# One 512-column matmul for high and low tokens in the second group's blocks

## The chip, the cores and the metric

The kernel runs on one core of a Trainium2 chip. The metric is the device time of one execution in microseconds, the median of several runs.

## The reference

Two layers of a streaming encoder trunk. 512 prompt tokens and 8 x 16 tokens of running streams (640 in all, model width 1024) pass through the same weights. Cut to its frame, one layer is:

```
def half_ffn(x, norms, w_gu, w_down):
    h = rms_norm(x, norms[0])
    g, u = jnp.split(h @ w_gu, 2, axis=-1)
    return x + 0.5 * rms_norm((jax.nn.silu(g) * u) @ w_down, norms[1])

x = half_ffn(x, norm_ffn1, ffn1_w_gate_up, ffn1_w_down)        # hidden width 2816
m, st = token_mixer(rms_norm(x, norm_mix[0]), past, w_in, w_out, ...)
x = x + rms_norm(m, norm_mix[1])
x = half_ffn(x, norm_ffn2, ffn2_w_gate_up, ffn2_w_down)
```

`token_mixer` projects with `w_in` (2888 columns), runs three groups of heads on the result (sparse attention over the top keys of an indexer, a gated linear recurrence in chunks of 64 with carried state, a causal depthwise convolution of 31 taps), joins them to 1024 columns and projects with `w_out`. All arithmetic is float32.

## The kernel before

Channels lie on partitions and tokens on the free axis. The tokens are two groups: A has 384, B ("the second group") 256. For each group every stage runs by itself: first FFN (`f1a`, `f1b`), input projection (`pa`, `pb`), output projection (`oa`, `ob`), second FFN (`f2a`, `f2b`). One list of 668 blocks fixes the order: per layer `f1a`, the first 10 blocks of `f1b`, `pa`, the rest of `f1b`, `oa`, `pb`, the first 60 blocks of `f2a`, `ob`, the rest of `f2a`, `f2b`.

A block makes 128 output channels for a group's tokens. Its kinds are `g` and `u` (gate and up), `d` (down), `p` (input projection) and `o` (output projection). An FFN runs in three chunks of 8, 8 and 6 hidden tiles: a chunk is that many pairs of `g` and `u` blocks and then eight `d` blocks, whose k-steps are the chunk's hidden tiles; the `d` sums of the chunks are added in `g.y`. All other blocks have eight k-steps.

Float32 products are made of float32r parts. A weight block comes by DMA into `stage` (two tiles, each of two blocks; line 300). ScalarE (ACT) rounds it to a high part (`split_hi`, line 314) and VectorE (DVE) subtracts that to get the low part (`split_lo`, line 321), three blocks ahead, in a ring of three. The tokens too are kept as a high and a low part: `v[:, 0]` and `v[:, 1]` of `hr` (normed input) or `hid` (hidden values), 2048 elements apart. Each k-step is three matmuls into the block's PSUM bank, one of three in turn: high weight by high tokens, high weight by low tokens, low weight by high tokens (lines 1728 to 1730). Each loads its weight tile again.

DVE evicts a block (lines 1844 to 1867): `g` and `p` times the norm's factor, `u` times silu of `g`, `o` and the first chunk's `d` by a copy, later `d` by adding to `g.y`. ACT takes silu (1764), rounds the hidden value (1767) and squares the last sums for the next norm (1775); DVE makes the hidden value's low part (1823).

All engines run their instructions in this block order, and waits on semaphores are by count: `used` (PE is done with a block), `evac` (its bank is free), `w_hi` and `w_lo` (the weight parts are there), `hid_ready`. In a block PE waits for `w_lo` of this block and `evac` of three before; ACT waits for `used`, splits the weights of three blocks later and then does the block's own work; DVE waits for `used`, evicts, does what is hidden beside the block, and splits. Hidden beside blocks are the norms' `Lead` parts (15 ticks), and the `Mixer` of a group, which has one tick per block: the mixer of A lies beside `pa` and `f1b` from its 11th block on. Its recurrence has seven levels two ticks apart: PE's `level` (line 927) waits at line 920 for `scored`, which DVE raises after `fold` (1446 to 1470) and `keep` (1477, 1486) of the level before; `take` (1428, 1436) picks the top keys on DVE in the same ticks. At its end `MixLead` makes `hr_a` for `oa` in three ticks: ACT's high parts (498), DVE's low parts (505), after `o_copied` (ACT 1201).

Of the kernel before, what the change touches and what calls it, by code (L numbers as in the profile page):

```python
# [21 lines left out]
ALU = mybir.AluOpType  # L22
ACT = mybir.ActivationFunctionType
# [77 lines left out]
def build(nc, ins, outs):  # L101
    stack = ExitStack()
    with stack:
# [5 lines left out]
        def sem(name):  # L109

            if name not in sems:
                sems[name] = stack.enter_context(nc.semaphore(name))
            return sems[name]
# [22 lines left out]
        B = Group("b", 256, 384, (3, 4))  # L136
# [16 lines left out]
        sg = sb("sg", [128, 2, A.n])  # L153
        sq_x = sb("sq_x", [128, 2, A.n])
# [17 lines left out]
        ps = stack.enter_context(nc.psum_tensor("ps", [128, 8, 512], F32))  # L172
# [40 lines left out]


        w_in = [sem(f"w_in{j}") for j in range(2)]
        w_hi, w_lo, used, evac = (sem(n) for n in ("w_hi", "w_lo", "used", "evac"))
        silu, hid_hi, hid_ready = (sem(n) for n in ("ffn_silu", "ffn_hid_hi", "ffn_hid_ready"))

        F, P, O = "ffn", "proj", "outp"
        tiles, blocks, runs = [], [], []  # L220
# [44 lines left out]
        stages = {}  # L265
# [43 lines left out]
        def split_hi(act, n):  # L309

            if n < n_blocks:
                b = blocks[n]
                act.wait_ge(w_in[b.tile % 2], landed[b.tile])
                act.activation(split_of(b, 0), raw_of(b), ACT.Copy).then_inc(w_hi, 1)  # L314
# [1289 lines left out]
        for l in range(DEPTH):  # L1604
            f1a, f1b, pa, pb, oa, ob, f2a, f2b = (
                stages[name, l] for name in ("f1a", "f1b", "pa", "pb", "oa", "ob", "f2a", "f2b"))
# [46 lines left out]
        def second(st, b):  # L1653
            return b is st.blocks[1] and opens(st, st.blocks[0])

        STORED = 16 * 2 * KD

        with nc.Block() as block:
# [32 lines left out]
            @block.tensor  # L1691
            def _(pe):
                pe.wait_ge(ident_in, 16)
                pe.wait_ge(zeroed, 1)

                def table_row(h):

                    if h == 0:
                        pe.wait_ge(const_in, 80)
                    elif h >= 2:  # L1700
                        pe.wait_ge(table_ready, h - 1)
                    for c in range(2):
                        r = slice(64 * c, 64 * c + 32)
                        mm = pe.matmul(ps[:, 4 + 2 * (h % 2) + c, 0:HREL], t_rel[r, h:h + 1].to_broadcast([32, 128]),
                                       t_hot[r], start=True, stop=True)
                    mm.then_inc(table_mm, 1)

                for st, mine in runs:
                    g = st.group
                    for b in mine:  # L1710
                        if b.b == 0:
                            for tick in EARLY:
                                st.lead.pe(pe, tick)
                        pe.wait_ge(w_lo, b.b + 1)
                        if b.b >= 3:
                            pe.wait_ge(evac, b.b - 2)
                        v = g.hid if b.kind == "d" else g.hr
                        if b.kind == "d" and b.opens:
                            pe.wait_ge(hid_ready, b.hid + b.nk - 2)
                        hi, lo = split_of(b, 0), split_of(b, 1)  # L1720
                        out = ps[:, b.b % 3, 0:g.n]
                        for n in range(b.nk):
                            k = MIX_ORDER[n] if b.kind == "o" else n
                            if b is st.blocks[0]:
                                pe.wait_ge(*st.lead.split.at(n + 1))
                            if b.kind == "d" and b.opens and k >= b.nk - 2:
                                pe.wait_ge(hid_ready, b.hid + k + 1)
                            pe.matmul(out, hi[:, k], v[:, 0, k], start=(n == 0), stop=False)  # L1728
                            pe.matmul(out, hi[:, k], v[:, 1, k], start=False, stop=False)  # L1729
                            mm = pe.matmul(out, lo[:, k], v[:, 0, k], start=False, stop=(n == b.nk - 1))  # L1730
                        mm.then_inc(used, 1)
                        if opens(st, b):
                            st.lead.pe(pe, 12)
                        if second(st, b):
                            st.lead.pe(pe, 14)
                        if 20 <= b.b < 28:
                            table_row(b.b - 20)
                        for part, tick in beside(b):
                            part.pe(pe, tick)
                for tick in EARLY:  # L1740
                    last_b.pe(pe, tick)

            @block.scalar
            def _(act):
# [3 lines left out]
                for st, mine in runs:  # L1748
                    g = st.group
                    for b in mine:  # L1750
# [5 lines left out]
                        if opens(st, b):  # L1756
                            st.lead.act(act, 12)
                        act.wait_ge(used, b.b + 1)
                        split_hi(act, b.b + 3)
                        if opens(st, b):  # L1760
                            st.lead.act(act, 14)
# [53 lines left out]
            def _(dve):  # L1815
                dve.wait_ge(par_first, 16)
                l0, l1 = t_lbe[:, 0:2], t_lbe[:, 2:4]
                late_lo = None

                def hidden_lo(b, g):  # L1820

# [6 lines left out]
                for st, mine in runs:  # L1828
                    g = st.group
                    for b in mine:  # L1830
# [10 lines left out]
                        dve.wait_ge(used, b.b + 1)  # L1841
                        if b.b:
                            dve.wait_ge(evac, b.b)
                        src = ps[:, b.b % 3, 0:g.n]
                        if b is st.blocks[0] and st.kind != O:
                            dve.wait_ge(*st.lead.rs_done.at(1))
                        if b.kind == "g":
                            dve.tensor_tensor(sg[:, 0, 0:g.n], src, g.rs[:], ALU.mult).then_inc(evac, 1)
                            if late_lo is not None:
                                hidden_lo(late_lo, g)  # L1850
                                late_lo = None
                        elif b.kind == "u":
                            dve.wait_ge(silu, b.hid + 1)
                            if b.hid:
                                dve.wait_ge(hid_ready, b.hid)
                            dve.tensor_tensor(sg[:, 1, 0:g.n], sg[:, 0, 0:g.n], src, ALU.mult).then_inc(evac, 1)  # L1856
                            if b.last:
                                dve.wait_ge(evac, b.b + 1)
                                hidden_lo(b, g)
                            else:  # L1860
                                late_lo = b
                        elif b.kind == "p":
                            dve.tensor_tensor(g.proj[:, b.at], src, g.rs[:], ALU.mult).then_inc(evac, 1)
                        elif b.kind == "o" or b.first:
                            dve.tensor_copy(g.y[:, b.at], src).then_inc(evac, 1)
                        else:
                            dve.tensor_tensor(g.y[:, b.at], g.y[:, b.at], src, ALU.add).then_inc(evac, 1)
# [165 lines left out]
```

## Time and profile before

| | us |
|---|---|
| median of 3 runs | 2802.74 (2801.02 to 2803.62) |
| the profiled execution: its own time | 2806.7 |
| its span, first to last instruction | 2804.9 |
| PE busy in it | 2699.3 |
| DVE, ACT, POOL busy | 1759.0, 1433.6, 518.8 |

PE is TensorE's matmuls, PEld its weight loads (beside the matmuls), POOL is GpSimd and SP the queue that issues the DMAs. Matmuls overlap in the pipeline, so the time of one is longer than the distance between two starts. The mean granted TensorE clock is 0.99 of full speed.

### The profile page before, as it was taken

Reading aid. Unit: us, or ns where it says so; the run is one execution under the profiler, and the core shown is the slowest. Engines: PE = TensorE matmul, PEld = TensorE weight load, DVE = VectorE, ACT = ScalarE, POOL = GpSimd, SP = SyncE. Lnnn points to the kernel's source line nnn. Section 1 sums busy time; section 2 is a strip of 40 time slices with the busy share of each in tenths; the row PEclk is TensorE's granted clock in tenths of the full one; section 3 lists DMA queues with packets and bytes.
Section 4 is the critical chain, followed back from the end, with each engine's and each line's share of the span. In section 5 each row is a group of like instructions: output and inputs, shape, how many; then the busy total and the mean of one; then the engine's idle time right before and its main releaser. Section 6 shows DMA issues by size and latency. Waiting matters only on the chain.

```text
span 2804.9 us, 46888 instructions
## 1 busy us (share of the span) xinstructions
PE 2699.3 (96%) x18660; PEld 2572.8 (92%) x18660; DVE 1759.0 (63%) x2823; ACT 1433.6 (51%) x2339; POOL 518.8 (18%) x483
## 2 busy tenths in 40 slices
PE   8999999999998999999999999989999999999998
PEld 8999899888988998999999999988898899889998
DVE  5444659865788453585654446697567875436765
ACT  5433547466555563464443335465665555544543
POOL 1000217311213320120010001362121133102000
PEclk9999999999999999999999999999999999999999
DMA  4343333343543343345543333333534434433654
GB/s 173 112 160 123 132 132 123 124 165 131 176 125 106 131 152 111 122 153 170 176 141 130 120 122 134 132 124 126 171 135 165 124 106 137 148 100 118 203 181 136
DMA packets 107737, 389.33 MB, mean 139 GB/s; under 512 B 19776, under 2 KB 42240, under 8 KB 76800
## 3 DMA queue, kind: packets, MB, share of 16 engines
q1 hardware_dynamic: 106480, 383.65, 40.8%
q8 instruction: 149, 2.44, 0.3%
q10 hardware_dynamic: 1040, 2.69, 0.3%
q14 instruction: 68, 0.56, 0.1%
HBM read 376.10 MB, written 10.19 MB: 138 GB/s over the span
## 4 chain that ended last, share of the span: by engine, by line
PE 80%; DVE 9%; ACT 5%; issue 3%; POOL 2%; DMA 1%; SPq 0%; DVEq 0%; POOLq 0%; ACTq 0%
PE ps L1728 24%; PE ps L1730 23%; PE ps L1729 23%; DVE wr L321 3%; POOL proj_a L1279 2%; ACT wr L314 1%; DVE shared L1428 1%; DVE shared L1436 1%; PE ps L1068 1%; PE ps L927 1%; ACT L1764 1%; PE ps L1080 1%; PE ps L823 1%; ACT L1184 1%; PE ps L1093 1%
## 5 line engine op out<-in xcount | busy, mean ns | idle before, releaser
L314 ACT ACTIVATE wr<-stage 128x1024 fp32r<-128x1024 f32 (+1 forms) x668 | 693.1, 1038 | 1173.1 <-PE ps L1730 1144.8
L321 DVE TENSOR_TENSOR wr<-stage,wr 128x1024 fp32r<-128x1024 f32 (+1 forms) x668 | 830.8, 1244 | 171.3 <-ACT wr L314 164.4
L1728 PE MATMUL ps<-hr_a,wr 128*128 128x384 f32 x1904 | 649.4, 341 | 20.1 <-DMA cst<-in_consts 13.6
L1730 PE MATMUL ps<-hr_a,wr 128*128 128x384 f32 x1904 | 638.7, 335 | 0.0
L1729 PE MATMUL ps<-hr_a,wr 128*128 128x384 f32 x1904 | 638.5, 335 | 0.0
L1728 PE MATMUL ps<-hr_b,wr 128*128 128x256 f32 x1904 | 553.4, 291 | 13.5 <-DVE wr L321 11.6
L1729 PE MATMUL ps<-hr_b,wr 128*128 128x256 f32 x1904 | 542.5, 285 | 0.0
L1730 PE MATMUL ps<-hr_b,wr 128*128 128x256 f32 x1904 | 542.2, 285 | 0.0
L1728 PEld LDWEIGHTS ps<-hr_a,wr 128*128 128x128 f32 x1904 | 359.0, 189 | 38.5 <-DMA cst<-in_consts 13.6
L1728 PEld LDWEIGHTS ps<-hr_b,wr 128*128 128x128 f32 x1904 | 369.0, 194 | 24.0 <-DVE wr L321 15.6
L1729 PEld LDWEIGHTS ps<-hr_b,wr 128*128 128x128 f32 x1904 | 369.3, 194 | 0.5
L1730 PEld LDWEIGHTS ps<-hr_b,wr 128*128 128x128 f32 x1904 | 368.8, 194 | 0.0
L1729 PEld LDWEIGHTS ps<-hr_a,wr 128*128 128x128 f32 x1904 | 359.2, 189 | 0.1
L1730 PEld LDWEIGHTS ps<-hr_a,wr 128*128 128x128 f32 x1904 | 358.9, 188 | 0.0
L1728 PE MATMUL ps<-hid_a,wr 128*128 128x384 f32 x704 | 239.2, 340 | 2.2 <-DVE wr L321 2.2
L1730 PE MATMUL ps<-hid_a,wr 128*128 128x384 f32 x704 | 235.4, 334 | 0.0
L1729 PE MATMUL ps<-hid_a,wr 128*128 128x384 f32 x704 | 235.3, 334 | 0.0
L1856 DVE TENSOR_TENSOR sg<-sg,ps 128x384 f32<-128x384 f32 (+1 forms) x176 | 85.4, 485 | 211.2 <-PE ps L1730 205.8
L1728 PE MATMUL ps<-hid_b,wr 128*128 128x256 f32 x704 | 204.6, 291 | 2.9 <-DVE hid_b L1823 2.9
L1729 PE MATMUL ps<-hid_b,wr 128*128 128x256 f32 x704 | 200.7, 285 | 0.0
L1730 PE MATMUL ps<-hid_b,wr 128*128 128x256 f32 x704 | 200.4, 285 | 0.0
L1279 POOL TENSOR_TENSOR proj_b<-proj_b,free_b 128x256 f32<-128x256 f32 x120 | 113.9, 949 | 288.0 <-ACT free_b L1220 279.6
(327 smaller groups left out, 3741.6 us busy)
## 6 DMA issues: line engine op xcount, KB each, us to landing
stage<-in_wgu SPq DMA_DIRECT2D x176, 1024.0 KB, 4.9
stage<-in_wd SPq DMA_DIRECT2D x128, 512.0 KB, 4.3
stage<-in_w_in SPq DMA_DIRECT2D x48, 1024.0 KB, 5.0
stage<-in_wd SPq DMA_DIRECT2D x64, 384.0 KB, 3.6
stage<-in_w_out SPq DMA_DIRECT2D x16, 1024.0 KB, 4.9
proj_a<-in_ic SPq DMA_DIRECT2D x16, 256.0 KB, 6.2
free_b<-bias_table SPq DMA_DIRECT2D x16, 256.0 KB, 4.7
free_b<-in_kc SPq DMA_DIRECT2D x16, 256.0 KB, 5.0
```

The costliest lines, as they stand in the source:

```text
L314: act.activation(split_of(b, 0), raw_of(b), ACT.Copy).then_inc(w_hi, 1)
L321: dve.tensor_tensor(split_of(b, 1), raw_of(b), split_of(b, 0).bitcast(F32), ALU.subtract).then_inc(w_lo, 1)
L823: pe.matmul(ps[:, 5 + n % 3, 0:keys_of(t)], pg[r:r + 64, QI + hd // 2, self.cols(t)], kk[r:r + 64, 0:keys_of(t)], start=True, stop=True).t ...
L927: mm = pe.matmul(self.pair_of(t)[:, a, 128 * gg:128 * gg + 128], self.kp[64 * a:64 * a + 64, gg, cols], self.qp[64 * a:64 * a + 64, gg, cols],
L1068: mm = pe.transpose(ps[:, 7, 128 * kt:128 * kt + 128], self.pb[:, u % 3, 128 * kt:128 * kt + 128], ident)
L1080: mm = pe.matmul(ps[:, self.out_bank(u), at:at + 64], self.pt[:, u % 2, 128 * kt:128 * kt + 128], tok_v[:, kt, r:r + 64], start=(kt == 0), ...
L1093: pe.matmul(o, self.vcb[:, b % 3, kt, r:r + 64], self.pt[:, u % 2, 128 * kt + r:128 * kt + r + 64], start=(kt == 0), stop=False)
L1279: pool.tensor_tensor(self.yc[:, gg], self.yc[:, gg], self.product[:, n % 2], ALU.add).then_inc(self.tap_added.sem, 1)
L1728: pe.matmul(out, hi[:, k], v[:, 0, k], start=(n == 0), stop=False)
L1729: pe.matmul(out, hi[:, k], v[:, 1, k], start=False, stop=False)
L1730: mm = pe.matmul(out, lo[:, k], v[:, 0, k], start=False, stop=(n == b.nk - 1))
L1856: dve.tensor_tensor(sg[:, 1, 0:g.n], sg[:, 0, 0:g.n], src, ALU.mult).then_inc(evac, 1)
```

## The change

For blocks of the second group that `wide` names (all `d` and `o` blocks, and the `g` and `u` blocks of `f2b` from its 21st block on) a k-step is two matmuls. One takes the high weight by both token parts, 2 x 256 columns, into the two halves of the bank; the other takes the low weight by the high tokens into the first half. The eviction adds the halves. For `d` and `o` DVE does so with a second instruction into `g.y`, which waits for the first. For `g` and `u` ACT first copies the second half to `low_copy` (in `sq_x`), DVE adds the first half to that into `sg`, waits for this, and goes on as before from `sg`.

```diff
+        WIDE_FROM = 20
+        def wide(st, b):
+            if st.group is not B:
+                return False
+            return b.kind in "od" or (b.kind in "gu" and st in (stages["f2b", 0], stages["f2b", 1])
+                                      and b.b - st.blocks[0].b >= WIDE_FROM)
+        low_copy = sq_x[:, 0, 0:B.n]
...
+                        both = ps[:, b.b % 3, 0:2 * B.n].rearrange("p (a n) -> p a n", a=2)
...
+                            if wide(st, b):
+                                if n:
+                                    pe.matmul(out, lo[:, k], v[:, 0, k], start=False, stop=False)
+                                mm = pe.matmul(both, hi[:, k], v[:, :, k], start=(n == 0), stop=(n == b.nk - 1))
+                                if n == 0:
+                                    pe.matmul(out, lo[:, k], v[:, 0, k], start=False, stop=False)
+                                continue
...
                         act.wait_ge(used, b.b + 1)
+                        if wide(st, b) and b.kind in "gu":
+                            act.wait_ge(evac, b.b)
+                            act.activation(low_copy, ps[:, b.b % 3, B.n:2 * B.n], ACT.Copy).then_inc(copied, 1)
                         split_hi(act, b.b + 3)
...
-                        src = ps[:, b.b % 3, 0:g.n]
+                        src, low = ps[:, b.b % 3, 0:g.n], ps[:, b.b % 3, B.n:2 * B.n]
...
+                        if wide(st, b):
+                            n_halves += 1
+                            if b.kind in "gu":
+                                dve.wait_ge(copied, b.copy + 1)
+                                if b.kind == "u" and b.hid:
+                                    dve.wait_ge(hid_ready, b.hid)
+                                to = sg[:, "gu".index(b.kind), 0:g.n]
+                                dve.tensor_tensor(to, src, low_copy, ALU.add).then_inc(halves, 1)
+                                src = to
+                            elif b.kind == "o" or b.first:
+                                dve.tensor_copy(g.y[:, b.at], src).then_inc(halves, 1)
+                                src = low
+                            else:
+                                dve.tensor_tensor(g.y[:, b.at], g.y[:, b.at], src, ALU.add).then_inc(halves, 1)
+                                src = low
+                            dve.wait_ge(halves, n_halves)
...
-                        elif b.kind == "o" or b.first:
+                        elif (b.kind == "o" or b.first) and not wide(st, b):
                             dve.tensor_copy(g.y[:, b.at], src).then_inc(evac, 1)
```

## Rows read from the trace of the kernel before

**Rows 1.** The page: span, busy time of the engines, and the chain by engine.
```profile
span 2804.9 us, 46888 instructions
...
PE 2699.3 (96%) x18660; PEld 2572.8 (92%) x18660; DVE 1759.0 (63%) x2823; ACT 1433.6 (51%) x2339; POOL 518.8 (18%) x483
...
PE 80%; DVE 9%; ACT 5%; issue 3%; POOL 2%; DMA 1%; SPq 0%; DVEq 0%; POOLq 0%; ACTq 0%
```

**Rows 2.** Timeline of PE (start, length), first and last of runs; window with clock.
```profile
1393.39 0.28 PE L1729 MATMUL ps<-hr_b,wr 128*128 128x256 f32 x1
...
1394.35 0.28 PE L1728 MATMUL ps<-hid_b,wr 128*128 128x256 f32 x1
...
1500.03 0.33 PE L1730 MATMUL ps<-hid_a,wr 128*128 128x384 f32 x1
...
1501.07 0.33 PE L1730 MATMUL ps<-hid_a,wr 128*128 128x384 f32 x1
...
1267.20 0.41 PE L1730 MATMUL ps<-hid_b,wr 128*128 128x256 f32 x1
...
1267.84 0.41 PE L1730 MATMUL ps<-hid_b,wr 128*128 128x256 f32 x1
...
1267.00:1271.00 4.00, 4.00 (x20) 4.00 (x20) 0.38 (x1) 0.49 (x2) 0.00 (x0) 0.50 0.69 216
```

**Rows 3.** Groups by line: an eviction on DVE, a PSUM copy on ACT.
```profile
L1865 DVE COPY proj_b<-ps 128x256 f32<-128x256 f32 x48 | 20.2, 421 | 26.4 <-PE ps L1730 26.2
...
L418 ACT ACTIVATE rs_b<-ps x6: 367/383/383, 99.6 to 2605.0; 128x256 f32<-128x256 f32 x6
```

**Rows 4.** Window, `f2b` from its first down chunk: length, PE, PEld, DVE, ACT, POOL.
```profile
1281.00:1389.00 108.00, 108.00 (x902) 108.00 (x902) 65.33 (x88) 49.14 (x65) 0.00 (x0) 1.00 0.52 176
```

**Rows 5.** The same columns: A's recurrence levels beside `f1b`, one window per layer.
```profile
485.78:534.25 48.47, 43.34 (x401) 41.16 (x400) 47.94 (x92) 24.73 (x38) 19.76 (x18) 1.00 0.37 129
1868.94:1917.42 48.48, 43.33 (x401) 41.15 (x400) 47.96 (x92) 24.73 (x38) 19.75 (x18) 1.00 0.37 130
```

**Rows 6.** Timeline of DVE and PE at that window's start; idle time in brackets.
```profile
485.78 0.42 DVE L1865 COPY proj_b<-ps 128x256 f32<-128x256 f32 x1 [1.66 <-PE ps L1730]
...
490.64 0.41 DVE L1865 COPY proj_b<-ps 128x256 f32<-128x256 f32 x1
490.98 0.41 DVE L1428 MAX8 shared<-shared 128x8 f32<-128x256 f32 x1
491.42 0.09 DVE L1436 MATCH_VALUE_LOAD shared<-shared 128x8 f32 x1
...
492.95 1.22 DVE L321 TENSOR_TENSOR wr<-stage,wr 128x1024 fp32r<-128x1024 f32 x1
494.32 0.42 DVE L1865 COPY proj_b<-ps 128x256 f32<-128x256 f32 x1
...
489.61 1.61 PE L927 MATMUL ps<-proj_a 64*128 64x128 f32 x24 [0.99 <-issue]
```

**Rows 7.** Timeline of ACT and PE from the end of `f1b` into `oa`.
```profile
681.90 1.06 ACT L314 ACTIVATE wr<-stage 128x1024 fp32r<-128x1024 f32 x1 [0.59 <-DMA stage<-in_w_out]
...
686.47 0.42 ACT L1775 ACTIVATE sq_y<-proj_b 128x256 f32<-128x256 f32 x1 [1.00 <-DVE proj_b L1867]
...
690.58 0.45 PE L1728 MATMUL ps<-hr_a,wr 128*128 128x384 f32 x1 [1.08 <-DVE hr_a L505]
```

**Rows 8.** Timeline of `f2b`: into its last down chunk, and its last eviction.
```profile
1394.58 0.40 ACT L1767 ACTIVATE hid_b<-sg 128x256 fp32r<-128x256 f32 x1
...
1395.09 0.42 DVE L1823 TENSOR_TENSOR hid_b<-sg,hid_b 128x256 fp32r<-128x256 f32 x1 [0.83 <-ACT hid_b L1767]
...
1395.57 0.39 PE L1728 MATMUL ps<-hid_b,wr 128*128 128x256 f32 x1
...
2792.86 0.42 DVE L1867 TENSOR_TENSOR proj_b<-proj_b,ps 128x256 f32<-128x256 f32 x1 [1.74 <-PE ps L1730]
```

**Rows 9.** The page's DMA issues: KB of one, median us to landing.
```profile
stage<-in_wgu SPq DMA_DIRECT2D x176, 1024.0 KB, 4.9
```

More of the change, by code:

```diff
@@ L215, in build @@
         w_in = [sem(f"w_in{j}") for j in range(2)]
-        w_hi, w_lo, used, evac = (sem(n) for n in ("w_hi", "w_lo", "used", "evac"))
+        w_hi, w_lo, used, evac, halves = (sem(n) for n in ("w_hi", "w_lo", "used", "evac", "halves"))
+        copied = sem("low_copied")
         silu, hid_hi, hid_ready = (sem(n) for n in ("ffn_silu", "ffn_hid_hi", "ffn_hid_ready"))
@@ L1654, in second @@
             return b is st.blocks[1] and opens(st, st.blocks[0])
+        WIDE_FROM = 20
[5 more added lines that the diff above has]
+        low_copy = sq_x[:, 0, 0:B.n]
+        n_copies = 0
+        for st, mine in runs:
+            for b in mine:
+                if wide(st, b) and b.kind in "gu":
+                    b.copy = n_copies
+                    n_copies += 1
         STORED = 16 * 2 * KD
@@ L1758, in _ @@
                         act.wait_ge(used, b.b + 1)
+                        if wide(st, b) and b.kind in "gu":
+                            act.wait_ge(evac, b.b)
+                            act.activation(low_copy, ps[:, b.b % 3, B.n:2 * B.n], ACT.Copy).then_inc(copied, 1)
                         split_hi(act, b.b + 3)
@@ L1818, in _ @@
                 late_lo = None
+                n_halves = 0
                 def hidden_lo(b, g):
```

## The prediction

> **What bounds the kernel now.** I read the page first: TensorE (PE) is busy 96% of the span and carries 80% of the chain that ended last [rows 1]. A busy PE need not be at its limit, so the starts of its matmuls come next. In steady stretches they follow without a gap: eight steps of the second group (256 columns, a new weight tile each) take 0.96 us, 120.0 ns each; six steps of the first group (384 columns) take 1.04 us, 173.3 ns each [rows 2]. The 128 columns between them cost 53.3 ns, which is 2.4 columns per ns, the upper clock level. So a matmul costs its columns plus a fixed 13.3 ns, the same at both sizes, and the change pays that part less often. At half clock three steps take 0.64 us, 213.3 ns, which is 256 columns at 1.2 GHz with nothing added [rows 2]. There the change saves nothing.
>
> Then I looked for stretches that PE does not set. Two windows, one per layer, show VectorE (DVE) busy 47.9 of 48.5 us: the gated recurrence's level folds and the top-k rounds run on DVE there, beside the second group's first FFN [rows 5]. In each round PE stands before its level matmuls (0.99 us in the row shown) until DVE has folded and kept the level before [rows 6]. A wait of the profile's "issue" kind is named by the code here: line 920 waits for `scored`, which DVE raises.
>
> **The change part by part.** *Matmuls.* Wide k-steps per layer: down 176 in each of the two FFNs, output 8 x 8 = 64, gate/up 28 blocks x 8 = 224; together 640, 1280 in two layers. Each step ran three matmuls, 3 x 120.0 = 360.0 ns, and now runs 512 columns and 256 columns. The line through the two sizes gives 226.7 for 512, so 346.7: 13.3 ns less, **-17.1 us** over 1280 steps if PE sets the pace everywhere. No row shows a 512-column matmul of this kind. From below, a fixed part of zero as at half clock gives 213.3 (26.7 saved per step); from above, two 256-column matmuls end to end give 240.0 (nothing saved). I take the line, because both of its points carry the same fixed part.
>
> The Trainium skill, page TensorE: Matmul & The Clock Gate, section Back-to-back issue gap, puts a warm matmul at N/2.4 + 2.5 ns. That is 109 for 256 columns, where the trace has 120.0, and 215.8 for 512; by its 512 and the row's 120.0 a step would save 24.2 ns. The 256-column row speaks against its fixed part, so the line stands.
>
> *Down and output evictions* (416 k-steps per layer, 56 blocks). One DVE instruction of 0.42 us becomes two, and the second waits for the first [rows 3]. An instruction in a stream starts 0.34 us after the one before (490.64, 490.98), whereas one that waits for its DVE predecessor starts 0.44 after it (490.98, 491.42) [rows 6]. A block's eviction thus takes 0.44 + 0.34 in place of 0.34: about 0.45 us more with the small gap. Bounds: 0.34 if the wait is free, 0.55 if it costs what a cross-engine handover does. Queued behind it on DVE are the mixer's work and the weight split for three blocks later; ScalarE's (ACT's) square waits for it too.
>
> *Gate/up evictions* (28 per layer, second FFN, chunks 2 and 3). ACT copies 128x256 out of PSUM, 0.38 us, as its row for that shape [rows 3], ahead of its weight split; DVE adds the halves (0.45 with its wait) ahead of the multiply. In that stretch DVE is busy 65.3 and ACT 49.1 of 108 us [rows 4]; some 37 blocks there add 17 to DVE and less than 12 to ACT, so both stay under PE, and the bank must be free only two blocks later. A 1 MB weight tile lands in 4.9 us [rows 9] and is wanted every two blocks, 5.55 us instead of 5.76. I cost all this at nothing; without that cover it would be at most the 3.0 us that chunks 2 and 3 of gate/up save per layer.
>
> *The DVE-bound stretch.* The first chunk's eight down blocks of each first FFN lie at its head. The first one's extra instruction falls into DVE's 1.66 us idle before 485.78. The other seven come after it, and from there DVE idles only once, 0.15 us (492.95 + 1.22 to 494.32) [rows 6]. So 7 x 0.45 - 0.15 = 3.0 us per layer is added to the path, as every level waits for DVE. The 64 steps there save nothing (0.85 us per layer). Together **+6.0 us, and 1.7 us of the gross gain lost**.
>
> *End of the first FFN.* Chunks 2 and 3 of its down blocks should give 112 x 13.3 ns = 1.5 us per layer. But then the output projection needs `hr_a`, made from proj_a by ACT and DVE in turns. ACT's weight split waits for the w_out transfer (0.59 us at 681.90), which DVE's split of an earlier block releases: that comes earlier by the 1.1 us PE saved so far, less 0.45. Behind it ACT's squares wait for the evictions (1.00 us at 686.47; the next block repeats it), and PE waits for `hr_a` (1.08 us) [rows 7]. Two evictions lie on that chain: -0.65 + 0.9 = +0.25 per layer. So **3.0 us of gain lost and +0.5**.
>
> *Hidden values before a down chunk.* The last up block's product now waits for copy, add and multiply. Before a six-step chunk, the last step already starts late: `hid_b` is done at 1395.51 and the matmul starts at 1395.57 [rows 8]. Copy 0.38 and add 0.45, less what ACT's split already covered, move it 0.6 us, and PE arrives 0.07 earlier: +0.65, two such openings, 1.3. Before an eight-step chunk there are two more steps of room: 0.1 each. **+1.5 us.**
>
> *The rest.* After the last block nothing covers the eviction (2792.86): **+0.45** [rows 8]. Blocks at half clock, or whose last step waits for DVE anyway (the first down block of chunk 1 in each second FFN, the first output block), save nothing: **0.4 lost**. The gain of the output blocks stays, as PE's next wait is for sums that are ready before its following block ends.
>
> *Sum:* -17.1 + 1.7 + 6.0 + 3.0 + 0.5 + 1.5 + 0.45 + 0.4 = -3.5 us against the profiled execution (span 2804.9, its own time 2806.7). The median of the runs, 2802.74, is 4.0 below that time; the same difference on it gives **2799.2 us**.
>
> **Rivals.**
> 1. *The fixed part grows with the columns* (two bursts of 256, one for each half of the moving operand, which lie 2048 elements apart): slower. The wide matmul takes 240.0, nothing is saved, and the costs remain: 6.0 + 2 x (0.45 + 0.9) + 1.2 + 0.45 = 10.4, so 2813. Each ns beyond 226.7 costs 1.15 us (1152 steps outside the DVE-bound stretch), so it loses from about 230 ns on. For it: no row has such a matmul. Against: the fixed part did not grow from 256 to 384 columns.
> 2. *The extra DVE work is absorbed.* If the levels have room that I don't see, the 6.0 isn't paid and the 1.7 comes back: 2791.5. For it: PE itself is busy 43.3 of 48.5 us in that stretch [rows 5], so a small reshuffle might hide some. Against: DVE's gaps there are 0.15 us, and PE's waits recur each round.
> 3. *A smaller fixed part for the wide matmul*, as at half clock: about 216 ns saves 10.7 more on 1152 steps, 12.3 us: 2787. The page cited above asks for this one. Against: the two sizes of the row agree to a tenth of a ns.
>
> **How the numbers follow.** Forecast 0.66, its own range 2793 to 2805 (0.34 to 0.55 per eviction moves it by 2 each way; four us at half clock, as in [rows 2], cost 2, and stretches of that kind may come or go). Rival 1: 0.12. Rival 2: 0.14. Rival 3: 0.08. The range 2789 to 2808 takes in the forecast and rival 2, and leaves out rivals 1 and 3. A measurement of this kernel can tell 0.2%, 5.6 us, from no change: faster means under 2797.1. The forecast goes under that with about 0.27 (0.18), rival 2 nearly always, rival 3 always: 0.40. Slower is rival 1 with a little of the forecast: 0.13. The remaining 0.47 is within 0.2%.
>
> **What would show it.** In the profile after: wide matmuls starting 0.227 us before the narrow ones that follow, and blocks of 2.77 us where 2.88 stood in the second FFN's chunks 2 and 3 (240 is rival 1, 216 rival 3). The DVE-bound window longer by 3 us with DVE still near 99% busy, PE's wait before a level near 1.5 us (unchanged waits: rival 2). PE's waits for `hr_a` at the output projection no shorter than before. PE's stall at the last step of a six-step chunk near 0.8 us. The forecast fails if the wide interval is off by 5 ns, if the second FFN's chunks show ACT or DVE ahead of PE in the waits, or if the half-clock stretches multiply.

## The result and the profile after

The changed kernel takes 2819.14 us (median of 4 runs, 2818.23 to 2820.09), the kernel before 2803.18 us in the same comparison (2801.02 to 2803.94): ratio 1.0053, 95% interval 1.004 to 1.0066, so 16.0 us slower. The forecast of 2799.2 us and its range up to 2808 missed it, and the sign with it.

The page of the changed kernel, the lines that answer to [rows 1]:

```profile
span 2817.1 us, 44580 instructions
...
PE 2693.6 (96%) x17380; PEld 2505.7 (89%) x17380; DVE 1830.6 (65%) x2991; ACT 1459.0 (52%) x2395; POOL 519.3 (18%) x483
...
PE 79%; DVE 10%; ACT 5%; issue 3%; POOL 2%; DMA 1%; DVEq 0%; POOLq 0%; SPq 0%; ACTq 0%
```

TensorE (PE) lost 1280 instructions and only 5.7 us of busy time. VectorE (DVE) gained 168 instructions and 71.6 us, close to the 168 x 0.42 = 70.6 us that the change adds. So the page's totals don't show the loss; it has to be looked for by stage. The two profiled executions are 12.2 us apart (spans 2817.1 and 2804.9).

The place shows when the first matmul of every block is set against that of the same block before. The changed kernel is 2.5 us ahead at the start of the down blocks of `f1b`'s first chunk in layer 0, and 8.1 us behind eight blocks and one more later; in layer 1 it goes from 8.9 to 17.4 us behind at the same place. These two stretches lose 10.6 and 8.5 us. Nothing else moves by more than 4 us in one stage except `f2b` of layer 0, which gains 5.9, 2.4 of it in one block, which before runs at half clock and the changed kernel doesn't (1266.63 to 1271.90 in before; [rows 2] has a part of it). A stage without any wide block, `f2a` of layer 0, moves by 2.8 us too, so two or three us in one stage of one trace say little. Now the windows of the first of these stretches, from block start to block start (length, then busy time of PE, PEld, DVE, ACT, POOL with counts, granted clock, DMA share, GB/s). Before:

```profile
474.64:515.95 41.31, 36.31 (x339) 34.73 (x337) 37.95 (x72) 20.14 (x29) 21.17 (x19) 0.96 0.38 128
```

After:

```profile
472.16:524.05 51.89, 39.93 (x274) 34.58 (x272) 47.17 (x83) 20.50 (x30) 23.51 (x20) 0.87 0.29 102
```

DVE's busy time grows by 9.2 us, of which eight second evictions explain 3.4. Another 4.1 are two of the three products of the recurrence's fold, as the groups of DVE in that window show (line, engine, operation, shapes, count, busy us, mean ns, idle before); for the rest, three more instructions fall into the longer window. After,

```profile
L1462 DVE TENSOR_TENSOR free_a<-free_a 128x192 f32<-128x192 f32 (+2 forms) x3 | 3.2, 1082 | 0.0
L1460 DVE TENSOR_TENSOR proj_a<-proj_a,free_a 128x384 f32<-128x384 f32 x3 | 2.5, 826 | 0.0
```

where before had, for the same two products,

```profile
L1459 DVE TENSOR_TENSOR proj_a<-proj_a,free_a 128x384 f32<-128x384 f32 x3 | 1.7, 551 | 0.0
...
L1461 DVE TENSOR_TENSOR free_a<-free_a 128x192 f32<-128x192 f32 (+2 forms) x3 | 0.8, 268 | 0.0
```

The third product, on 192 columns or fewer from the second level on, takes 1.08 us in the mean in place of 0.27. The timelines of DVE and POOL show why. Before, at the first level (start, length, idle in brackets):

```profile
486.59 0.55 DVE L1459 TENSOR_TENSOR proj_a<-proj_a 128x384 f32<-128x384 f32 x1
487.06 0.55 DVE L1461 TENSOR_TENSOR free_a<-proj_a 128x384 f32<-128x384 f32 x1
487.43 2.21 POOL L1279 TENSOR_TENSOR proj_a<-proj_a,shared 128x384 f32<-128x384 f32 x2 [4.74 <-ACT shared L1218]
```

After, the same place with its eviction (it answers to the first row of [rows 6]), then two products of the second level, and PE's level matmuls:

```profile
483.69 0.42 DVE L1887 COPY proj_b<-ps 128x256 f32<-128x256 f32 x1 [1.21 <-PE ps L1750]
484.14 0.42 DVE L1913 TENSOR_TENSOR proj_b<-proj_b,ps 128x256 f32<-128x256 f32 x1
...
484.95 0.55 DVE L1460 TENSOR_TENSOR proj_a<-proj_a 128x384 f32<-128x384 f32 x1
485.33 2.32 POOL L1280 TENSOR_TENSOR proj_a<-proj_a,shared 128x384 f32<-128x384 f32 x2 [4.75 <-ACT shared L1219]
485.42 1.37 DVE L1462 TENSOR_TENSOR free_a<-proj_a 128x384 f32<-128x384 f32 x1
...
495.30 1.37 DVE L1460 TENSOR_TENSOR proj_a<-proj_a,free_a 128x384 f32<-128x384 f32 x1
496.60 1.15 DVE L1462 TENSOR_TENSOR free_a<-free_a 128x192 f32<-128x192 f32 x1
...
488.77 1.61 PE L928 MATMUL ps<-proj_a 64*128 64x128 f32 x24 [2.31 <-issue]
499.72 0.58 PE L928 MATMUL ps<-proj_a 64*128 64x128 f32 x2 [3.55 <-DVE proj_a L1487]
```

The convolution's tap additions on POOL are released by ScalarE (ACT) and start 1.65 us after the eviction's first instruction in both kernels (485.78 to 487.43; 483.69 to 485.33). The fold is queued on DVE behind the second eviction, 0.45 us later than before. Before, the third product started 0.37 us ahead of POOL's addition; now POOL starts 0.09 us ahead, and the product ends at 486.79, 0.41 us after POOL's first addition, which takes 1.05 us of the 2.32 that the row shows for two. At the second level two of the three products are caught. PE's waits before its level matmuls grow with it (2.31 and 3.55 us; 0.99 in [rows 6]), and the window's granted clock falls from 0.96 to 0.87.

### The profile page after: what moved, and what is told of

The parts are those of the page before. It is cut to its first block, busy times and chain, and to the rows that moved or that the text cites. A ratio compares the mean times of both kernels' runs of the same rounds, so it can differ in the third digit from the quotient of the medians.

```text
span 2817.1 us, 44580 instructions
## 1 busy us (share of the span) xinstructions
PE 2693.6 (96%) x17380; PEld 2505.7 (89%) x17380; DVE 1830.6 (65%) x2991; ACT 1459.0 (52%) x2395; POOL 519.3 (18%) x483
## 4 chain that ended last, share of the span: by engine, by line
PE 79%; DVE 10%; ACT 5%; issue 3%; POOL 2%; DMA 1%; DVEq 0%; POOLq 0%; SPq 0%; ACTq 0%
PE ps L1754 19%; PE ps L1756 18%; PE ps L1755 18%; PE ps L1750 9%; PE ps L1749 4%; DVE wr L322 3%; POOL proj_a L1280 2%; ACT wr L315 1%; PE ps L928 1%; DVE shared L1429 1%; DVE shared L1437 1%; PE ps L1069 1%; ACT L1793 1%; PE ps L1081 1%; PE ps L824 1%
## 5 line engine op out<-in xcount | busy, mean ns | idle before, releaser
L1754 PE MATMUL ps<-hr_b,wr 128*128 128x256 f32 x1328 | 391.3, 295 | 12.0 <-DVE wr L322 11.8
L1755 PE MATMUL ps<-hr_b,wr 128*128 128x256 f32 x1328 | 380.2, 286 | 0.0
L1756 PE MATMUL ps<-hr_b,wr 128*128 128x256 f32 x1328 | 379.9, 286 | 0.0
L1754 PEld LDWEIGHTS ps<-hr_b,wr 128*128 128x128 f32 x1328 | 259.5, 195 | 21.9 <-DVE wr L322 15.3
L1755 PEld LDWEIGHTS ps<-hr_b,wr 128*128 128x128 f32 x1328 | 259.6, 195 | 0.6
L1756 PEld LDWEIGHTS ps<-hr_b,wr 128*128 128x128 f32 x1328 | 258.8, 195 | 0.0
L1750 PE MATMUL ps<-hid_b,wr 128*128 128x512 f32 x704 | 252.7, 404 | 0.0
L1902 DVE TENSOR_TENSOR sg<-sg,ps 128x384 f32<-128x384 f32 (+1 forms) x148 | 73.7, 498 | 199.9 <-PE ps L1756 194.6
L1750 PE MATMUL ps<-hr_b,wr 128*128 128x512 f32 x576 | 197.4, 396 | 0.0
L1749 PE MATMUL ps<-hid_b,wr 128*128 128x256 f32 x608 | 171.9, 283 | 4.0 <-DVE hid_b L1853 3.9
L1280 POOL TENSOR_TENSOR proj_a<-proj_a,shared 128x384 f32<-128x384 f32 x120 | 148.9, 1241 | 101.0 <-ACT shared L1219 88.1
```

What stands on the lines that cost most here:

```text
L1280: pool.tensor_tensor(self.yc[:, gg], self.yc[:, gg], self.product[:, n % 2], ALU.add).then_inc(self.tap_added.sem, 1)
L1749: pe.matmul(out, lo[:, k], v[:, 0, k], start=False, stop=False)
L1750: mm = pe.matmul(both, hi[:, k], v[:, :, k], start=(n == 0), stop=(n == b.nk - 1))
```

## The experiments

All medians are set against the kernel before on the same chip: 2803.86 us for e1 to e4, 2803.36 for e5 to e8, 2803.10 for e9 to e11. Theory 1: the loss is made in these sixteen blocks (eight a layer); 1a says by DVE's second eviction, 1b by the folds that it pushes behind POOL, 1c in part by TensorE's clock. The rivals: the wide matmul itself costs, or the loss is spread.

### e1: the sixteen blocks narrow

```diff
         def wide(st, b):
             if st.group is not B:
                 return False
+            if st.kind == F and st.half == 1 and b.kind == "d" and b.first:
+                return False
```

> The changed kernel, but the sixteen down blocks of f1b's first chunk (eight per layer, the ones that run beside the recurrence's levels) keep the three narrow matmuls and the single eviction. Theory 1 (the loss is made in these sixteen blocks: the changed kernel falls behind by 10.5 us there in layer 0 and by 9.2 us in layer 1): 2819.1 - 19.7 = 2799.4 us, about 3.5 us faster than before, and no half-clock stretch among these blocks. Rival (the wide matmul saves nothing anywhere, and the rest of the loss, 2.9 us at the end of f1b and the half-clock stretches of f2a and ob, stays): 2813 to 2819 us.

Measured: 2798.8 us (2795.99 to 2802.68), 5.1 below before, ratio 0.9983 (0.9974 to 0.9992), and 21.1 below the changed kernel by these differences. Theory 1 had 19.7 for the latter. The rest of the change does gain.

### e2: only the sixteen blocks wide

```diff
-            return b.kind in "od" or (b.kind in "gu" and st in (stages["f2b", 0], stages["f2b", 1])
-                                      and b.b - st.blocks[0].b >= WIDE_FROM)
+            return st.kind == F and st.half == 1 and b.kind == "d" and b.first
```

> The changed kernel, but only these sixteen down blocks of f1b's first chunk are wide; all others are narrow as before. Theory 1: before plus some 15 to 20 us, 2818 to 2823 us (the gain of the other wide blocks is gone too). Rival (the loss is spread over the stages): within 3 us of before, 2800 to 2806 us. The sum of the prediction for these blocks, 3.0 us a layer less 1.3 us of matmul time saved, would give 2806 us.

Measured: 2827.27 us (2826.61 to 2829.67), 23.4 above before, ratio 1.0087 (1.0074 to 1.01); 4 us above the top of what theory 1 gave. 128 wide steps out of 1280 cost more than the whole change; by the trace the two stretches are 9.2 and 9.9 us longer than before.

### e3: a second eviction without a wide matmul

```diff
...
                         elif b.kind == "o" or b.first:
+                            if st.kind == F and st.half == 1 and g is B:
+                                dve.tensor_copy(g.y[:, b.at], src).then_inc(halves, 1)
+                                n_halves += 1
+                                dve.wait_ge(halves, n_halves)
                             dve.tensor_copy(g.y[:, b.at], src).then_inc(evac, 1)
```

> The kernel before, all matmuls narrow; only in the sixteen down blocks of f1b's first chunk VectorE evicts twice (a copy of the same sum, a wait for it, and the copy again), so that its sequence is as long as with two PSUM halves. Theory 1a (it is VectorE's longer eviction, not the form of the matmuls, that costs here): as the kernel with these blocks alone wide or 1 to 3 us above it, 2817 to 2824 us, with the stretched folds and the half-clock stretches that the changed kernel shows. Rival (the 512-column matmul and its two-run operand disturb these blocks): 2 x 3.0 us as the prediction had it for the added instruction, 2809 us, or less.

Measured: 2824.94 us (2816.93 to 2829.35), 21.1 above before, ratio 1.0075 (1.0062 to 1.0088). No matmul differs from before, and the loss is there (by the trace the two stretches are 10.7 and 10.3 us longer), with the same order of DVE and POOL:

```profile
482.75 0.42 DVE L1867 COPY proj_b<-ps 128x256 f32<-128x256 f32 x1 [1.23 <-PE ps L1730]
483.21 0.42 DVE L1870 COPY proj_b<-ps 128x256 f32<-128x256 f32 x1
...
484.39 2.32 POOL L1279 TENSOR_TENSOR proj_a<-proj_a,shared 128x384 f32<-128x384 f32 x2 [4.78 <-ACT shared L1218]
484.48 1.37 DVE L1461 TENSOR_TENSOR free_a<-proj_a 128x384 f32<-128x384 f32 x1
```

The matmul's form is out as the cause; DVE's sequence is in. It doesn't yet say whether by its length or by what it runs into.

### e4: POOL kept behind the fold

```diff
+                i, ph = divmod(T - self.lv0, 2)
+                if not s and ph == 1 and 1 <= i < 7:
+                    pool.wait_ge(*self.folded_t.at(i))
                 for m in self.taps_at(T):
```

> The changed kernel, but from the recurrence's second level to its seventh POOL waits for VectorE's fold of the level before it starts the convolution's tap additions of that tick. Theory 1b (the loss beyond the added instruction's 0.45 us comes from folds that overlap POOL's additions and take 1.0 to 1.4 us instead of 0.2 to 0.55): the folds go back to below 0.6 us and the stretch costs 3 to 5 us a layer instead of 10, 2805 to 2810 us. Rival (the overlap costs VectorE nothing, the added instruction and the lower clock are all): no change or slower, 2818 to 2825 us, since POOL's additions come later.

Measured: 2806.01 us (2803.83 to 2810.86), 2.2 above before, ratio 1.001 (1.0002 to 1.0019): 13.8 of the 16 us are gone, with every matmul and eviction of the change in place. The window of the same nine blocks, the fold's third product in it, and POOL's wait:

```profile
474.70:518.93 44.23, 35.70 (x274) 30.93 (x272) 41.30 (x80) 20.46 (x29) 22.73 (x19) 0.96 0.35 119
```

```profile
487.04 0.55 DVE L1463 TENSOR_TENSOR proj_a<-proj_a 128x384 f32<-128x384 f32 x1
487.51 0.55 DVE L1465 TENSOR_TENSOR free_a<-proj_a 128x384 f32<-128x384 f32 x1
...
488.14 1.01 POOL L1283 TENSOR_TENSOR proj_a<-proj_a,shared 128x384 f32<-128x384 f32 x1 [5.41 <-DVE free_a L1465]
```

The product is back at 0.55 us, the stretch costs 44.23 - 41.31 = 2.9 us in this layer (the prediction's 3.0), and the granted clock is back at 0.96. In layer 1 it costs 4.4 us, but there it also differs by -1.4 (e9) to +1.5 us (e1) from before in kernels that evict once in it. Theory 1b is shown: the order of the two engines decides, and the clock follows from it.

### e9: the same wait in the kernel before

The three lines of e4, put into the kernel before.

> The kernel before with e4's wait alone: POOL's tap additions wait for VectorE's fold. Theory 1b (the wait only restores an order that before has anyway, POOL starting 1.30 us after the fold): within 1.5 us of before, so that e4's 7.2 us above the kernel without the sixteen blocks are the added instruction, 2 x 7 x 0.45 = 6.3 us and little else. Rival (the wait itself costs, POOL's additions pile up behind it): before plus 4 us or more, 2807 us.

Measured: 2804.44 us (2801.35 to 2807.16), 1.3 above, ratio 1.0002 (0.9994 to 1.0011): no difference that can be measured. So e4's 2.2 - (-5.1) = 7.3 us above e1 are nearly all the added instruction, for which the prediction had 6.0.

### e7: a shorter second eviction

Against e3:

```diff
-                                dve.tensor_copy(g.y[:, b.at], src).then_inc(halves, 1)
+                                dve.tensor_copy(g.y[:, b.at, 0:64], src[:, 0:64]).then_inc(halves, 1)
```

> The kernel before, and as in e3 a second eviction on VectorE in the sixteen down blocks, but of 64 columns instead of 256, some 0.2 us instead of 0.42. In before the fold's third product starts 0.36 us ahead of POOL's addition (fold at 486.12, 486.59, 487.06, POOL at 487.43). Theory 1b (a threshold: only a delay over 0.36 us lets POOL go first, and then VectorE waits for it): the folds stay at 0.55 us and less, and the cost is the instruction alone, 14 x 0.25 = 3 to 4 us, 2807 us. Rival (the cost grows with the delay): 21 us x 0.25/0.45 = 12 us, 2815 us.

Measured: 2805.82 us (2800.83 to 2808.21), 2.5 above before, ratio 1.0005 (0.9996 to 1.0014): not clear of no change.

```profile
482.72 0.23 DVE L1867 COPY proj_b<-ps 128x64 f32<-128x64 f32 x1 [1.37 <-PE ps L1730]
482.98 0.42 DVE L1870 COPY proj_b<-ps 128x256 f32<-128x256 f32 x1
...
484.26 0.55 DVE L1461 TENSOR_TENSOR free_a<-proj_a 128x384 f32<-128x384 f32 x1
484.37 2.46 POOL L1279 TENSOR_TENSOR proj_a<-proj_a,shared 128x384 f32<-128x384 f32 x2 [4.70 <-ACT shared L1218]
```

A delay of 0.26 us leaves the product 0.11 us ahead of POOL, and it keeps its 0.55 us; now it is POOL that takes longer (2.46 for two, 2.21 before). An instruction of 0.23 us in each block costs 2.5 us in all, one of 0.42 us costs 21, where a slope would give 12 for the shorter one: a threshold.

### e8: TensorE kept busy in its waits

```diff
                 i, ph = divmod(T - self.lv0, 2)
+                if ph == 0 and 2 <= i < 7 and not s:
+                    for _ in range(8):
+                        pe.matmul(ps[:, 3, 0:128], ident, ident, start=True, stop=True)
                 if ph == 0 and 0 <= i < 7:
                     self.level(pe, i)
```

> The changed kernel, and TensorE gets eight extra 128-column matmuls of the identity into an unused PSUM bank before each of the recurrence's levels 2 to 6, where it waits 2 to 3.5 us, so that it stays busy; nothing reads them. VectorE's added eviction and busy time explain 8 of the 10.4 us that the stretch costs in layer 0. Theory 1c (the rest is TensorE at half clock after its longer waits): the half-clock stretches in the sixteen blocks go and the time falls by up to 2.4 us a layer, 2814 to 2817 us. Rival (the clock costs nothing there, VectorE sets the pace whatever TensorE's clock): 2819 us, or 1 to 4 us more for the extra matmuls.

Measured: 2815.62 us (2813.94 to 2819.4), 12.3 above before, ratio 1.0046 (1.0033 to 1.0059): 3.7 us better than the changed kernel, inside what theory 1c gave, though the two intervals overlap. And the window doesn't bear the theory out:

```profile
471.00:523.20 52.20, 43.23 (x339) 38.30 (x337) 49.90 (x87) 21.25 (x32) 24.62 (x21) 0.97 0.30 102
```

The granted clock is 0.97 there in place of 0.87, DVE's idle time falls from 4.7 to 2.3 us, and the stretch is no shorter (52.20 and 51.89), as DVE is busy 2.7 us longer. In layer 1 it costs 10.5 us where the changed kernel's cost 8.5. The filled waits moved the order again: the fold's second product now meets POOL at all three later levels (1368 ns in the mean, where the changed kernel has 826), 1.6 us more in each layer. So the run doesn't isolate the clock. Less these 1.6 us, the stretches would cost 9.2 and 8.9 us, an estimate, against 10.6 and 8.5 in the changed kernel: the clock's share is small beside the 13.8 us of e4, and its size stays open. What the medians differ by lies elsewhere, if it is real: the mean granted clock of the whole run is 0.991 here and 0.987 in the changed kernel.

### e5: wide only in the late stages

```diff
+            if st.kind == F and st.half == 1:
+                return False
             return b.kind in "od" or (b.kind in "gu" and st in (stages["f2b", 0], stages["f2b", 1])
```

> The changed kernel, but all down blocks of f1b are narrow; wide remain the output blocks of ob and f2b's gate/up and down blocks. Theory 1 says that f1b's wide blocks gain nothing and that their end costs: with the sixteen blocks narrow the kernel still lost 2.0 us (layer 0) and 1.0 us (layer 1) at the end of f1b, gained 0.6 us in each ob, 5.9 us in f2b of layer 0 (of which some 2.4 us is a half-clock stretch that before shows there) and 4.3 us in f2b of layer 1. So before less 9 us: 2795 us. Rival (the end of f1b and the half-clock stretches come as they come, whatever f1b's blocks are): as the kernel without the sixteen blocks, 2798 to 2800 us.

Measured: 2796.21 us (2791.93 to 2798.68), 7.2 below before, ratio 0.9975 (0.9965 to 0.9985). The remaining wide blocks of `f1b` cost 7.2 - 5.1 = 2.1 us by the medians, whose intervals overlap, so the traces have to bear it out. In e1 the first fifteen of these blocks gain 0.8 and 0.9 us (layers 0 and 1). The last one and the first block of `oa` take it back and more: in layer 0 they are 2.2 to 3.8 us longer than before in the four runs that have them wide, and 0.0 to 0.4 in seven of the eight that don't (1.6 in e2). In the changed kernel, the rows that answer to [rows 7]:

```profile
690.15 1.06 ACT L315 ACTIVATE wr<-stage 128x1024 fp32r<-128x1024 f32 x1 [1.27 <-DMA stage<-in_w_out]
...
694.41 0.44 PE L1754 MATMUL ps<-hr_a,wr 128*128 128x384 f32 x1 [1.08 <-DVE wr L322]
695.18 0.42 ACT L1804 ACTIVATE sq_y<-proj_b 128x256 f32<-128x256 f32 x1 [1.47 <-DVE proj_b L1913]
...
699.74 0.69 PE L1754 MATMUL ps<-hr_a,wr 128*128 128x384 f32 x1 [1.54 <-DVE hr_a L506]
```

The square of ACT waits 0.46 us longer for the two evictions (1.47 and 1.00), as does the one of the next block, and PE for `hr_a` behind it (1.54 and 1.08). PE also gets a wait of 1.08 us at its first `oa` step that before hasn't, and then half a clock: the window from the last row on,

```profile
699.60:703.00 3.40, 3.26 (x11) 3.10 (x11) 2.25 (x4) 0.90 (x3) 0.00 (x0) 0.50 0.74 284
```

ACT's weight split, the first of the rows, waits 1.27 us for the `w_out` transfer, 0.59 before. The transfer starts when a split of DVE ends, and that split now meets a sum on POOL in the other order. Before and after:

```profile
676.10 0.95 DVE L321 TENSOR_TENSOR wr<-stage,wr 128x768 fp32r<-128x768 f32 x1
676.15 1.49 POOL L1808 TENSOR_TENSOR ssum_y_b<-ssum_y_b,sq_y 128x256 f32<-128x256 f32 x1 [1.63 <-ACT sq_y L1775]
```

```profile
683.82 0.74 POOL L1837 TENSOR_TENSOR ssum_y_b<-ssum_y_b,sq_y 128x256 f32<-128x256 f32 x1 [1.77 <-ACT sq_y L1804]
684.04 1.33 DVE L322 TENSOR_TENSOR wr<-stage,wr 128x768 fp32r<-128x768 f32 x1
```

### e6 and e11: what a wide matmul costs

e6, on top of e5, lays high and low tokens side by side:

```diff
-            g.hr = placed(f"hr_{g.name}", [128, 2, KD, g.n], F32R)
+            if g is B:
+                g.hrw = placed(f"hr_{g.name}", [128, KD, 2, g.n], F32R)[:]
+                g.hr = g.hrw.rearrange("p k a n -> p a k n")
...
-                                mm = pe.matmul(both, hi[:, k], v[:, :, k], start=(n == 0), stop=(n == b.nk - 1))
+                                mm = pe.matmul(both, hi[:, k], vw[:, k], start=(n == 0), stop=(n == b.nk - 1))
```

> The kernel with wide matmuls in ob and f2b alone (e5), but the second group's normalized activations and hidden values lie as [slice, high/low, token], so that the wide matmul's moving operand and its PSUM target are one run of 512 columns instead of two runs of 256. The wide matmul's cadence is 233 ns where the prediction took 226.7. Theory 2a (the second run costs the 6 ns): cadence 227 ns, 928 wide steps x 6 ns = 5.6 us less than e5. Theory 2b (a 512-column matmul takes 233 ns however its columns lie): same cadence, within 1 us of e5. Half-way to full rate, 213.3 ns, would be 18 us less.

e11, on top of e5, does the wide matmuls of a block one after the other (not in the blocks that open a stage or a chunk):

```diff
...
+                        if grouped:
+                            ks = [MIX_ORDER[n] if b.kind == "o" else n for n in range(b.nk)]
+                            for n, k in enumerate(ks):
+                                pe.matmul(both, hi[:, k], v[:, :, k], start=(n == 0), stop=False)
+                            for n, k in enumerate(ks):
+                                mm = pe.matmul(out, lo[:, k], v[:, 0, k], start=False, stop=(n == b.nk - 1))
...
```

> As e5, but a wide block does all its wide matmuls first and then all the narrow ones with the low part of the weights, instead of in turns (not in the blocks that open a stage or a chunk). A step costs 233 + 117 = 350 ns in turns, where 226.7 + 120 was predicted. Theory 2c (the change of form and target from matmul to matmul costs the 3.3 ns a step): 226.7 and 120, some 850 steps x 3.3 ns = 2.8 us less than e5. Theory 2b (the 512-column form takes what it takes): within 1 us of e5; 233 and 120 ns by the rows would be 2.5 us more.

Measured: e6 2795.76 us (7.6 below before, ratio 0.9972, 0.9962 to 0.9982), e11 2795.17 us (7.9 below, 0.9969, 0.9956 to 0.9981): both as e5 within the intervals. PE's starts in the changed kernel, in `f2b`:

```profile
1406.13 0.27 PE L1749 MATMUL ps<-hid_b,wr 128*128 128x256 f32 x1
1406.25 0.40 PE L1750 MATMUL ps<-hid_b,wr 128*128 128x512 f32 x1
1406.48 0.28 PE L1749 MATMUL ps<-hid_b,wr 128*128 128x256 f32 x1
...
1406.83 0.27 PE L1749 MATMUL ps<-hid_b,wr 128*128 128x256 f32 x1
```

In e6, and in e11 eight wide ones and eight narrow ones, then the last three of the wide ones by themselves:

```profile
1397.31 0.28 PE L1761 MATMUL ps<-hid_b,wr 128*128 128x256 f32 x1
...
1397.65 0.27 PE L1761 MATMUL ps<-hid_b,wr 128*128 128x256 f32 x1
...
1398.35 0.27 PE L1761 MATMUL ps<-hid_b,wr 128*128 128x256 f32 x1
```

```profile
1322.85 2.00 PE L1747 MATMUL ps<-hr_b,wr 128*128 128x512 f32 x8
1324.69 1.12 PE L1749 MATMUL ps<-hr_b,wr 128*128 128x256 f32 x8
...
1324.01 0.84 PE L1747 MATMUL ps<-hr_b,wr 128*128 128x512 f32 x3
```

A step takes 0.35 us in the first two (1406.13, 1406.48, 1406.83), a wide matmul 0.23 of it; in groups eight wide ones take 1.84 us, 230 ns each, and eight narrow ones 0.95 (to 1325.64). Gate/up blocks of eight steps have a median of 2.797 us in e5 and 2.793 in e11, against 2.880 before: 10.4 ns saved a step. The two runs of the operand don't explain the 3 ns that the step lies above the prediction's 346.7. The turns seem to: within e11's group the first five wide ones take 1.16 us, 232 ns each (1322.85 to 1324.01), and the last three 0.68, 227 each, which is the prediction's 226.7; it is so in all gate/up groups of its trace (medians by place 228 to 236 ns, then 226 or 227). In turns they never get there. So a wide matmul costs more for a while after narrow ones, and one change of form per block costs nearly what eight do. Why is open.

### e10: the links on the path narrow

On top of e5:

```diff
-            if st.kind == F and st.half == 1:
+            if st.kind == F and st.half == 1 or b is blocks[-1] or b.kind == "u" and b.last:
                 return False
```

> As e5 (wide in ob and f2b alone), but the last up block of each f2b chunk, whose hidden values the first down block waits for, and the program's last block are narrow. The changed kernel's first down blocks take 0.27 us (eight-step) and 0.76 us (six-step) more than before: 2 x 1.03 us, and 0.45 us at the end, less 40 steps x 10 ns = 0.4 us of matmul time: 2.1 us less than e5, 2794 us. Rival (the openings are covered by what follows, or the saved wait comes back at the next block): as e5, 2796 us.

Measured: 2793.76 us (2791.16 to 2796.3), 9.3 below before, ratio 0.9966 (0.9954 to 0.9978): the lowest median, 2.2 us more gained than in e5. The intervals of the two overlap, but the traces agree: the four down blocks that open a wide chunk are 0.42, 0.76, 0.34 and 0.78 us shorter than in e5. The opening of `f2b`'s last chunk in the changed kernel, the rows that answer to [rows 8]:

```profile
1402.04 0.42 DVE L1853 TENSOR_TENSOR hid_b<-sg,hid_b 128x256 fp32r<-128x256 f32 x1 [0.55 <-ACT hid_b L1796]
...
1402.52 0.39 PE L1749 MATMUL ps<-hid_b,wr 128*128 128x256 f32 x1 [0.80 <-DVE hid_b L1853]
```

In e10, where the last up block has one eviction:

```profile
1388.57 0.43 DVE L1855 TENSOR_TENSOR hid_b<-sg,hid_b 128x256 fp32r<-128x256 f32 x1 [0.84 <-ACT hid_b L1798]
1388.63 0.39 PE L1752 MATMUL ps<-hid_b,wr 128*128 128x512 f32 x1
...
1389.05 0.39 PE L1751 MATMUL ps<-hid_b,wr 128*128 128x256 f32 x1
```

The stall of 0.80 us has no row of its own any more; PE goes on 0.42 us after its matmul before (1388.63), 0.19 us late.

## Why the prediction was wrong

Three differences of medians cut the change into the parts of the sum: the sixteen blocks (the changed kernel less e1), `f1b`'s other wide blocks (e1 less e5), and the late stages (e5 less before). Each measured part can be off by 3 to 4 us, by the intervals.

| part | predicted | measured |
| --- | --- | --- |
| recurrence stretch, sixteen blocks | +6.0 | +21.1 |
| rest of `f1b`: gain used up, +0.5 | +0.5 | +2.1 |
| `ob` and `f2b`: -12.4 +1.5 +0.45 +0.4 | -10.0 | -7.2 |
| sum | -3.5 | +16.0 |

**The step that failed** is the DVE-bound stretch: "So 7 x 0.45 - 0.15 = 3.0 us per layer is added to the path". The seven instructions cost that: e4 has 2.9 us in layer 0 and 4.4 in layer 1, and e4 less e1 is 7.3 us for both layers against 6.0. What the step left out is that everything behind the added instruction moves by 0.45 us against an engine that doesn't move. POOL's additions are released by ACT, and DVE's third fold product had 0.37 us before them. The prediction read DVE's gaps and PE's waits in that window and didn't look at POOL's column, which stood in [rows 5] with 19.76 us busy; it listed what queues behind the instruction on DVE and who waits for it, not what runs beside it. That is 13.8 of the 15 us that the term is off (e4).

The Trainium skill, page SBUF — State Buffer, section Who interferes with whom, says that a VectorE instruction with two inputs in SBUF contends with a GpSimd instruction that reads SBUF, and that the one that issues first makes the other wait. The traces agree on both: the product takes 1.37 us when POOL starts 0.09 us ahead of it, and 0.55 when the product starts 0.11 ahead (e7), where POOL's two additions take 2.46 us in place of 2.21.

**The matmul's price**: "The line through the two sizes gives 226.7 for 512, so 346.7". Measured 230 to 233, and 349.6 a step: 10.4 ns saved and not 13.3. On the 928 steps of the late stages that is 9.7 us in place of 12.4, about the 2.8 us by which this part is off. Rival 1 had the direction right and its 240 wrong; rival 3's 216 isn't there. The line itself, read 128 columns beyond its points, holds for wide matmuls in a row (227 in e11); the sum took it for wide ones in turns with narrow ones.

**The end of `f1b`**: the gain is used up, as forecast, though it is 1.7 us in the trace of e1 (0.8 and 0.9) and not 3.0, and the evictions cost 0.46 at each of the two squares, as forecast. "That comes earlier by the 1.1 us PE saved so far, less 0.45" failed. The split that releases the transfer ends 8.3 us later than before (at 685.37 and 677.05), where the first down block of chunk 2 started 8.1 later: 0.2 us late, not 0.65 early. Started 0.22 us after POOL's sum, it takes 1.33 us in place of 0.95, so this is the same omission as above. A wait of 1.08 us appears in front of the first `oa` step besides, and the granted clock is 0.50 in the 3.4 us shown above.

**Hidden values and the tail**: +1.5 and +0.45 predicted, and e10 regains 2.2 us although its narrow steps give 0.4 back. The mechanism was right, the size a little low: in the traces of e1, e6 and e11 each six-step opening block is 0.76 us longer than before and each eight-step one 0.28, forecast at 0.65 and 0.1. The six-step opening stalls for 0.80 us where the prediction said "near 0.8".

**Gate/up evictions at nothing**: right. Over much the same blocks of `f2b` as in [rows 4], PE still is busy without a gap, with DVE at 82 of 109 us:

```profile
1290.40:1399.82 109.42, 109.35 (x625) 95.10 (x624) 82.29 (x130) 60.79 (x94) 0.00 (x0) 1.00 0.52 179
```

**"The half-clock stretches multiply"** stood among what would make the forecast fail. They did, but as a follower: with POOL kept behind the fold the window's clock is 0.96 again.

## What to carry to other kernels

Where an engine is busy to the last tenth of a microsecond, an added instruction costs its own time plus the coincidences it makes: list what the neighbours run in the same window, and how many tenths lie between their starts and those of the instructions that are pushed. Put such a change only into the stages where the engine that pays has room: the late stages alone, without the links on the path, gain 9.3 us, all stages lose 16. And extrapolate a price beyond the measured sizes with both neighbours' error on it, when a thousand instructions multiply it.

## What the runs showed of the hardware

A delay of 0.26 us on VectorE in each of sixteen blocks cost 2.5 us in all and one of 0.45 us cost 21 (e7, e3): the order in which two engines start decides. In the traces of all runs, at the four levels of both stretches, the fold's third product takes its usual time where DVE starts it before POOL's addition, be it by 0.09 us (e7), and 0.8 us more where POOL starts first, by 0.09 to 0.41 us. Once POOL is first, a product of 0.35 us takes 1.15 (the third of the second level, which is half as wide as the first level's of 0.55). A 512-column matmul with a weight of its own, in turns with 256-column ones, starts the next one 233 ns later in the median, whether its columns lie in one run or in two (e5, e6); in a group of eight the first five take 228 to 236 ns and the last three 226 or 227 (e11). 256 columns take 117 in the median in turns, 120 in a row.
